# One bias product with the table stationary, a repeated row in the stores, and no identity product at the begin

### What is the reference?

```python
# block 1 (the stage that the change touches)
proj = rms_norm(x, pre_w) @ w_in            # 512 x 6152; 8 of the columns are gdn_a, gdn_b
gdn_qkv = silu(causal_depthwise_conv(gdn_qkv, conv_w))
g    = -exp(a_log) * softplus(gdn_a + dt_bias)
beta = sigmoid(gdn_b)
o_g  = gated_delta_rule_chunked(q_g, k_g, v_g, g, beta)
...
# block 2 (where the bias is used)
dist_bias = rel_bias[t5_bucket(arange(512))]      # rel_bias: 32 buckets x 4 heads
bias = dist_bias[max(qpos - kpos, 0)]             # per head
pd = softmax(where(causal, sd + bias, -1e30))
```

### What does the change do?

Three things. The four products with `relb` (the table of one head repeated over 128 columns) become one, whose stationary operand is the table itself (32 x 4) and whose result has four partitions, one per head; it stands after the narrow products instead of inside a later tile. VectorE copies the result to `far_row`, and the stores to DRAM read this one partition 128 times; `far` comes by a small transfer from the table. The identity product at the begin goes. Counts of the semaphores move accordingly.

```diff
@@ Memory
-        self.relb = at("relb", r4 + 57 * KB, [32, 4, P])
-        self.fw = at("fw", r4 + 60 * KB, [P, 4, 384])
+        self.far_row = at("far_row", r4 + 60 * KB, [4, 384])
@@ sync_program
+            sp.dma_start(m.far, t["rel_bias_2"][FARTHEST].partition_broadcast(P)).then_inc(s.small_in, 16)
@@ tensor_program
-    def warm(bank, us):
-        for _ in range(int(us * 2400 / (4 * T))):
-            pe.matmul(bank, ident, over4(ident), start=True, stop=True)
...
     pe.transpose(banks[2][:, 0:73], m.stage[0:73, :], ident[0:73, 0:73]).then_inc(s.cols_T, 1)
-    warm(banks[3], 1.2)
     pe.wait_ge(s.cols, 1)
...
     narrow(m.wab_s, banks[5]).then_inc(s.small_pe, 1)
+    pe.wait_ge(s.small_in, 16 * 10)
+    pe.matmul(banks[4][0:4, 0:384], m.rel, m.hot, start=True, stop=True).then_inc(s.cols_T, 1)
     tiles.to(112)
-    pe.wait_ge(s.small_dve, 10)
+    pe.wait_ge(s.small_dve, 9)
     narrow_rows(m.ab_sums, banks[6]).then_inc(s.small_pe, 1)
-    tiles.to(116)
-    pe.wait_ge(s.small_dve, 9)
-    pe.wait_ge(s.tile_a[0], 1)
-    pe.wait_ge(s.tile_a[1], 1)
-    for h in range(4):
-        p = pe.matmul(banks[2 + h][:, 0:384], m.relb[:, h, :], m.hot, start=True, stop=True)
-        if h == 3:
-            p.then_inc(s.small_pe, 1)
     tiles.to(133)
-    pe.wait_ge(s.small_dve, 18)
+    pe.wait_ge(s.small_dve, 17)
@@ scalar_program
     exponential(X, s.v_dve, 1, s.v_sig)
+    act.wait_ge(s.cols, 2)
+    for h in range(4):
+        act.dma_start(m.skew[h, 0:P * 384].rearrange("(o p m) -> o p m", o=1, p=P),
+                      m.far_row[h:h + 1, :].unsqueeze(1).broadcast_to([1, P, 384])).then_inc(s.skew_out, 16)
     act.wait_ge(s.small_pe, 3)
-    for h in range(4):
-        act.copy(m.fw[:, h, :], banks[2 + h][:, 0:384]).then_inc(s.small_act, 1)
-    act.wait_ge(s.small_act, 11)
-    for h in range(4):
-        act.dma_start(m.skew[h, 0:P * 384].rearrange("(p m) -> p m", p=P), m.fw[:, h, :]).then_inc(s.skew_out, 16)
-    act.wait_ge(s.small_pe, 4)
@@ vector_program
-    dve.tensor_copy(m.relb, m.rel.unsqueeze(2).broadcast_to([32, 4, P])).then_inc(s.small_dve, 1)
     dve.wait_ge(s.small_pe, 1)
     dve.tensor_copy(m.ab_sums, banks[5][0:64, :]).then_inc(s.small_dve, 1)
+    dve.wait_ge(s.cols_T, 2)
+    dve.wait_ge(s.cols, 1)
+    dve.tensor_copy(m.far_row, banks[4][0:4, 0:384]).then_inc(s.cols, 1)
...
-    dve.wait_ge(s.small_act, 11)
-    dve.tensor_copy(m.far, m.fw[:, :, 0]).then_inc(s.small_dve, 1)
```

More of the change, by code:

```diff
@@ L61, in bucket @@
     return np.where(dist < exact, dist, large)
+FARTHEST = int(bucket(np.array([255]))[0])
 def shape_constants():
@@ L382, in sync_program @@
         if n == 10:
-            sp.wait_ge(s.small_dve, 31)
+            sp.wait_ge(s.small_dve, 29)
             sp.dma_start(m.cums, m.cumT).then_inc(s.cum_out, 16)
@@ L530, in delta_decay @@
         else:
-            pe.wait_ge(s.small_act, 14)
+            pe.wait_ge(s.small_act, 10)
         pe.wait_ge(s.decay_in, 2 * i + 1)
@@ L539, in delta_q_sum @@
         else:
-            pe.wait_ge(s.small_dve, 13)
+            pe.wait_ge(s.small_dve, 12)
         pe.matmul(banks[6], mat["ones"], MT if i else tmp, start=True, stop=True).then_inc(s.delta_ps, 1)
@@ L547, in delta_k_sum @@
         else:
-            pe.wait_ge(s.small_act, 11)
+            pe.wait_ge(s.small_act, 7)
         pe.matmul(banks[5], mat["ones"], XT, start=True, stop=True).then_inc(s.delta_ps, 1)
@@ L636, in stick_v_rows @@
         else:
-            pe.wait_ge(s.small_act, 11)
+            pe.wait_ge(s.cols, 2)
         pe.wait_ge(s.tile_a[1], 4 * i + 3)
@@ L883, in tensor_program @@
     tiles.to(98)
-    pe.wait_ge(s.small_dve, 26)
+    pe.wait_ge(s.small_dve, 24)
     narrow(m.wf_s, banks[2]).then_inc(s.small_pe, 1)
     tiles.to(111)
-    pe.wait_ge(s.small_dve, 28)
+    pe.wait_ge(s.small_dve, 26)
     narrow_rows(m.f_sums, banks[6]).then_inc(s.small_pe, 1)
     tiles.to(138)
-    pe.wait_ge(s.small_dve, 30)
+    pe.wait_ge(s.small_dve, 28)
     for j in range(NT):
@@ L909, in diff_v_rows @@
         else:
-            pe.wait_ge(s.small_dve, 31)
+            pe.wait_ge(s.small_dve, 29)
         pe.wait_ge(s.tile_b[0], 3 * i + 2)
@@ L1325, in scalar_program @@
     tile_a(3)
-    act.wait_ge(s.small_dve, 14)
+    act.wait_ge(s.small_dve, 13)
     act.activation(m.sp_e, m.sp_z, ACT.Abs).then_inc(s.small_act, 1)
@@ L1621, in scalar_program @@
     tile_b(4)
-    act.wait_ge(s.small_dve, 29)
-    log_of_sigmoid(fe, fz, s.small_act, 15)
+    act.wait_ge(s.small_dve, 27)
+    log_of_sigmoid(fe, fz, s.small_act, 11)
     tile_b(5)
@@ L1885, in vector_program @@
     dve.wait_ge(s.mats_in, 16)
-    dve.wait_ge(s.small_in, 16 * 9)
+    dve.wait_ge(s.small_in, 16 * 10)
     dve.tensor_copy(m.ident_b, ident).then_inc(s.small_dve, 1)
@@ L1906, in vector_program @@
     least(X, PP, s.v_sig, 3, s.v_dve)
-    dve.wait_ge(s.small_dve, 11)
+    dve.wait_ge(s.small_dve, 10)
     dve.tensor_scalar(m.lam_c, m.lam_c, LAM_INIT, None, ALU.add).then_inc(s.small_dve, 1)
@@ L1910, in vector_program @@
     dve.tensor_copy(m.ab, banks[6][:, 0:32].rearrange("p (c n) -> p c n", c=4)).then_inc(s.small_dve, 1)
-    dve.wait_ge(s.small_dve, 13)
+    dve.wait_ge(s.small_dve, 12)
     dve.tensor_tensor(m.sp_z, m.ab[:, :, 0:4], m.dtb.unsqueeze(1).broadcast_to([P, 4, 4]), ALU.add).then_inc(s.small_dve, 1)
@@ L1920, in vector_program @@
     dve.tensor_scalar(m.be, m.be, 1.0, None, ALU.add).then_inc(s.small_dve, 1)
-    dve.wait_ge(s.small_dve, 16)
+    dve.wait_ge(s.small_dve, 15)
     dve.scalar_tensor_tensor(m.gates[:, :, 0, :].rearrange("p h c -> p c h"), m.sp_z, -1.0,
@@ L1924, in vector_program @@
     dve.reciprocal(m.gates[:, :, 1, :].rearrange("p h c -> p c h"), m.be).then_inc(s.small_dve, 1)
-    dve.wait_ge(s.small_act, 11)
-    dve.tensor_copy(m.far, m.fw[:, :, 0]).then_inc(s.small_dve, 1)
-    dve.wait_ge(s.small_act, 14)
-    dve.wait_ge(s.small_dve, 18)
+    dve.wait_ge(s.small_act, 10)
+    dve.wait_ge(s.small_dve, 17)
     dve.tensor_tensor(m.gates[:, :, 2, :], m.gates[:, :, 2, :], m.gates[:, :, 1, :], ALU.mult).then_inc(s.small_dve, 1)
@@ L1933, in delta_decay @@
         if i == 0:
-            dve.wait_ge(s.small_dve, 9)
-            dve.wait_ge(s.small_act, 14)
+            dve.wait_ge(s.small_dve, 8)
+            dve.wait_ge(s.small_act, 10)
         dve.wait_ge(s.delta_ps, 8 * i + 2)
@@ L2225, in vector_program @@
         dve.tensor_tensor(m.bias_w[:, h, 384:512], m.bias_w[:, h, 384:512], mat["causal"], ALU.add).then_inc(s.small_dve, 1)
-    dve.wait_ge(s.small_act, 15)
+    dve.wait_ge(s.small_act, 11)
     dve.tensor_tensor(m.wf_s[:, :, 32:40], m.wf.rearrange("p (k n) -> p k n", k=8), m.wf_s[:, :, 0:8].bitcast(F32), ALU.subtract).then_inc(s.small_dve, 1)
     dve.tensor_scalar(m.sg_bc, m.sg_bc, 1.0 - LAM_INIT, None, ALU.mult).then_inc(s.small_dve, 1)
-    dve.wait_ge(s.small_pe, 5)
+    dve.wait_ge(s.small_pe, 4)
     dve.tensor_copy(m.f_sums, banks[2][0:64, :]).then_inc(s.small_dve, 1)
     fz, fe = stat[:, 0:32].rearrange("p (t h) -> p t h", t=4), stat[:, 32:64].rearrange("p (t h) -> p t h", t=4)
+    dve.wait_ge(s.small_pe, 5)
+    dve.tensor_tensor(fz, banks[6][:, 0:32].rearrange("p (t h) -> p t h", t=4), m.bfb.unsqueeze(1).broadcast_to([P, 4, 8]), ALU.add).then_inc(s.small_dve, 1)
+    dve.wait_ge(s.small_act, 14)
+    dve.scalar_tensor_tensor(m.fl, fz, 0.0, fe, ALU.min, ALU.subtract).then_inc(s.small_dve, 1)
     dve.wait_ge(s.small_pe, 6)
[L2233 to L2236, removed]
     dve.tensor_scalar(m.cumT, banks[7][0:8, :], -1.0, None, ALU.mult).then_inc(s.small_dve, 1)
@@ L2254, in diff_max @@
         if i == 0 and r == 0 and part == 0 and n == 0:
-            dve.wait_ge(s.small_dve, 27)
+            dve.wait_ge(s.small_dve, 25)
         if r:
@@ L2511, in delta_gates @@
         else:
-            pool.wait_ge(s.small_dve, 20)
+            pool.wait_ge(s.small_dve, 18)
             pool.wait_ge(s.skew_out, 64)
```

### What did one profiled run look like?

The page is one execution under the profiler, slowest core; times in us unless marked ns, Lnnn a source line. Parts: engine busy times, 40 slices in busy tenths (PEclk is TensorE's granted clock), DMA queues, the critical chain, the costliest instruction groups (busy, mean ns, idle before and its releaser), DMA issues.

```text
span 1125.6 us, 15293 instructions
## 1 busy us (share of the span) xinstructions
PE 1108.7 (99%) x5869; PEld 898.2 (80%) x5869; DVE 548.7 (49%) x1167; ACT 577.9 (51%) x1066; POOL 438.1 (39%) x236
## 2 busy tenths in 40 slices
PE   8999999999999999999999999999999999999997
PEld 7777877878778888889777777779888888888886
DVE  3638869779575314134345445735211114544444
ACT  5546766767767752254455556645322234333333
POOL 4144234342351444545122332324544445544441
PEclk9899999999999999999999999999999999999999
DMA  9222122221231323633322222212333333322212
GB/s 258 67 76 56 39 75 57 57 68 46 57 94 38 87 89 106 212 88 78 95 58 57 77 75 95 75 57 76 112 94 94 96 107 116 113 94 94 94 56 75
DMA packets 140378, 97.25 MB, mean 86 GB/s; under 512 B 8865, under 2 KB 124938, under 8 KB 140306
## 3 DMA queue, kind: packets, MB, share of 16 engines
q1 hardware_dynamic: 136704, 91.09, 27.6%
q10 hardware_dynamic: 3602, 5.18, 1.4%
HBM read 93.35 MB, written 2.90 MB: 86 GB/s over the span
## 4 chain that ended last, share of the span: by engine, by line
PE 94%; DVE 3%; ACT 1%; issue 1%; POOL 1%; DMA 1%; SPq 0%; DVEq 0%; ACTq 0%
PE bank L433 31%; PE bank L1176 14%; PE bank L1158 14%; PE bank L462 6%; PE bank L828 4%; PE bank L837 4%; PE bank L853 4%; PE bank L1189 2%; PE bank L998 1%; PE bank L651 1%; PE bank L669 1%; PE bank L594 1%; PE bank L982 1%; PE bank L989 1%; PE bank L582 1%; PE bank L963 1%
## 5 line engine op out<-in xcount | busy, mean ns | idle before, releaser
L2461 POOL TENSOR_TENSOR ring<-raw_ring,ring 128x1024 fp32r<-128x1024 f32 x160 | 391.7, 2452 | 593.0 <-ACT ring L1202 593.0
L433 PE MATMUL bank<-hT,ring 128*128 128x512 f32 x1536 | 404.0, 407 | 1.3 <-POOL ring L2461 1.3
L433 PEld LDWEIGHTS bank<-hT,ring 128*128 128x128 f32 x1536 | 279.3, 189 | 67.7 <-issue 13.5
L1202 ACT CAST ring<-raw_ring 128x1024 fp32r<-128x1024 f32 x160 | 167.4, 1048 | 112.1 <-PE bank L1176 90.3
L1176 PE MATMUL bank<-ring,ring_u 128*128 128x512 f32 x672 | 154.0, 391 | 0.0
L1158 PE MATMUL bank<-hT,ring 128*128 128x512 f32 x672 | 152.5, 389 | 0.0
L1176 PEld LDWEIGHTS bank<-ring,ring_u 128*128 128x128 f32 x672 | 126.2, 188 | 27.6
L1158 PEld LDWEIGHTS bank<-hT,ring 128*128 128x128 f32 x672 | 126.1, 188 | 26.1
L2436 DVE TENSOR_TENSOR ring_u<-u,ring_u 128x1024 fp32r<-128x1024 f32 x32 | 81.1, 2540 | 75.0 <-ACT ring_u L1790 75.0
L2441 DVE TENSOR_TENSOR u<-u 128x512 f32<-128x512 f32 x32 | 22.9, 715 | 139.2 <-ACT u L1797 139.2
L1797 ACT ACTIVATE u<-bank 128x512 f32<-128x512 f32 x32 | 19.1, 598 | 115.3 <-PE bank L1158 108.4
(11 more groups left out here) (298 smaller groups left out, 1521.4 us busy)
## 6 DMA issues: line engine op xcount, KB each, us to landing
raw_ring<-in_w_in SPq DMA_DIRECT2D x144, 256.0 KB, 3.3
raw_ring<-in_w_up SPq DMA_DIRECT2D x64, 256.0 KB, 3.1
raw_ring<-in_w_down SPq DMA_DIRECT2D x64, 256.0 KB, 2.8
raw_ring<-in_w_out SPq DMA_DIRECT2D x32, 256.0 KB, 2.8
x<-in_x SPq DMA_DIRECT2D x4, 512.0 KB, 5.6
raw_ring<-in_w_branch_sb SPq DMA_DIRECT2D x8, 256.0 KB, 2.9
raw_ring<-in_w_branch_gdn SPq DMA_DIRECT2D x8, 256.0 KB, 3.2
x<-in_x ACTq DMA_DIRECT2D x4, 512.0 KB, 5.9
```

Source lines behind the costliest of these rows:

```text
L433: p = pe.matmul(bank, m.slab_k8(n % 4)[:, a, k, :], m.hT[:, b, k, :], start=term == 0, stop=term == 23)
L1202: act.copy(m.ring[:, q, 0, :], m.raw_ring[:, q, :]).then_inc(s.slab_hi[q], 1)
L2461: pool.tensor_tensor(m.ring[:, q, 1, :], m.raw_ring[:, q, :], m.ring[:, q, 0, :].bitcast(F32), ALU.subtract).then_inc(s.slab_lo[q], 1)
```

### What were the times without the change?

| what | value |
|---|---|
| median of three runs | 1124.35 us |
| profiled execution, span | 1125.6 us |
| TensorE busy | 1108.7 us, 99% |
| ScalarE, VectorE, GpSimd busy | 577.9, 548.7, 438.1 us |
| the four spread products (line 511) | 3.94 us, from 47.16 us |
| the gate products (line 518) | 0.73 us, from 57.14 us |

### What was predicted before the run?

TensorE was taken as the limit, busy almost without a gap from 38 to 60 us. From 1124.35 us, a gain of 3.7 gave 1120.65; 0.4 for partial loss of clock made it 1121.0 us, range 1119.2 to 1124.4.

### What happened to the run time?

Slower: a run takes 0.87% more time than it did.

The kernel after takes 1134.49 us, median of four runs (1134.04 to 1135.69), against 1124.23 us before: ratio 1.0087, 95% interval 1.0074 to 1.0099. It is slower by about 10 us, outside the range of the forecast and on the other side of it. (A ratio here can differ from the quotient of the two medians given beside it by up to 0.0006.)

What follows compares the result with a forecast made beforehand.

Steps and rivals of the forecast that it cites:

- The copies and the change of source of the stores lie in idle time: ScalarE before the gate products, idle for 5.15 us: its four copies and the stores' new source were put at no effect.
- TensorE reaches the gate products sooner, but they wait for the gates: TensorE could be there at 51.4 us; VectorE's gates come about 53.3, so the products start near 53.4 instead of 57.1.
- 3.7 us gained: Whole gain: gate products start near 53.4 instead of 57.1 us, and all that follows moves with them.
- clock term: TensorE, 47 to 60.5 us: low clock loses 3.4 us, about 0.8 inside the four spread products and 2.6 behind them.
- the 5.7 us by which TensorE was to be sooner: TensorE before the gate products: 3.1 us from fewer spread products plus 2.6 us of clock behind them.
- Dropping the identity product frees nothing: At the begin: the product ends at 8.7 us, before the transposes at 9.17 can start, so no gain.
- The way to the other side: Half-clock stretches at the begin and before the gate products cost 3.4 and 3.4 - 1.3 us, giving 1126.2; slower 0.08.

### Why was the prediction wrong?

**The main cause.** Each of the four stores to DRAM read one partition 128 times instead of 128 partitions once, and they went at about 27 GB/s. With this edit alone, in the kernel before, the time was 1137.2 us against 1125.7 (ratio 1.0096); with the rest of the change and stores of the same size read from 128 partitions (constants in place of the bias) it was 1123.3 us (ratio 0.9977). The difference of the two ratios of the change with and without the slow source, 1.0087 and 0.9977, is 1.1%, about 12 us.

**"The copies and the change of source of the stores lie in idle time": the step that failed.** The prediction put the change of source at nothing. I looked at where ScalarE issues the stores (idle for 5 us before the gate results) and not at how long an issue holds ScalarE when the transfers are slow. For the four copies the step held: with them gone and the stores read from 128 partitions, ScalarE read the gates at 53.6 us, right behind the gate products.

The four stores are 4 x 128 x 1536 bytes = 786 KB; at 27 GB/s that is 29 us of transfer. Four issues took 1.85 us before and 12.9 us after, so ScalarE read the gates at 63.0 us, 5.1 us later than before, although they had been there since 53.5. TensorE's next tile also started 5.1 us later than in the profile before. That profile holds a half-clock stretch worth 3.3 us, of which the timed executions of the kernel before (1124.0 to 1124.7 us) show little by their times; against these the delay is, as an estimate, 5.1 + 3.3 = 8.4 us, and with 1.4 us for the slower products behind the wait nearly the whole loss of 10 us. From the first issue at 50.1 us, 3.4 of the 12.9 us could be hidden ahead of the gates. The row of before that would have warned is the window of 54 to 56 us, 333 GB/s over all the transfer engines: a transfer of this size is cheap only at such a rate. The Trainium skill, "SBUF — State Buffer", section "Door 1: The DMA port swizzle", has partitions 0 to 3 behind a single port of about 27 GB/s. The trace agrees: 25 to 29 GB/s in every 2 us from 52 to 76 us, and from the first issue to the last landing 30.6 us. Worked out from the page's figure, as an estimate, the stores need 29 us.

**What the slow stores held up.** First the queue that issued them, hence ScalarE's cast, GpSimd's split and TensorE's next tile: TensorE stood for 10.7 us at 56 us, and the clock was at 1.2 of 2.4 GHz until 70 us, which made the next 52 products 13.5 us long in place of 12.1. With the source spread over 128 partitions this tile started 9.4 us sooner and took 1.4 us less, 10.8 of the 11.0 us between the two spans. Moving the issues to SyncE took this wait away (1.3 us left) and gave back only a part: 1131.0 us, since GpSimd then waited 12 us for the stores to land and the next weights came late. The slow transfer is the cause, not the queue alone.

**"TensorE reaches the gate products sooner, but they wait for the gates": right.** Forecast 53.4 us, measured 52.7, with 0.66 us of waiting for VectorE's last operation. The prediction had the chain behind the row sums finish 0.8 us later, by the time of the moved product. It did start later, by 1.0 us (VectorE's copy of the sums at 47.10 instead of 46.14), but the small addition behind it took 0.18 us where it had taken 1.09, so the chain was on time again; why it was shorter stays open.

**"3.7 us gained": some 2.5 us of it hung on a clock term read from a single execution.** The sum took 2.6 us from the granted clock of 0.71 and 0.76 in the page of before. With a full clock in the same kernel (the run with only the source changed) the four products took 2.84 us and the gate products began at 53.9 us, not 57.1: the change then gains 53.9 - 52.7 = 1.2 us. The split of the clock term was off too: by the same comparison 1.1 us of it lay inside the four products and 2.2 behind them, not 0.8 and 2.6, so some 0.4 us stood twice in the 5.7 us by which TensorE was to be sooner; the wait for the gates hid that. And the gain was taken off 1124.35 us, the median of executions that by their times (1124.1 to 1124.7) show little of the stretch, while the stretch was read from one of about 1127 us. The half-clock stretch is in some executions of the kernel before: its timed values run from 1123.75 to 1127.73 us on one chip, those near 1124.2 with a mean clock of 0.999 to 1.000 and those near 1127.6 with 0.996, while nine runs with the four products gone and the stores spread lie between 1122.84 and 1123.84. So the assumed cause, the spread products, fits, but no run took them away alone, and the gain by the clock is an average over executions; in all 0.23% (0.13% to 0.33%), about 2.6 us where 3.7 was forecast.

**"Dropping the identity product frees nothing": right.** The transposes start at 9.2 us in the profiles of both kernels (at 9.4 with that product alone dropped, in a profile with a half-clock stretch there), and without that product alone the ratio is 1.0000 (0.9988 to 1.0012).

**The way to the other side** was named as two half-clock stretches, 1126.2 us. A stretch did come, but as a consequence of the 10.7 us wait, and costing 1.4 us; at the begin the kernel after had none, though two of the six profiles without the identity product have one, which cost 0.3 and 0.6 us. The wait before the gate products was 0.66 us, not 2, and brought no stretch. A slow transfer wasn't among the ways named.

### What carries over to other kernels?

Price a transfer by the partitions that it reads, not by its bytes or its number of rows alone: repeating one row out of one partition made a cheap-looking store up to twelve times as long to land (24.9 us for 2.1). Here the cheap place for repetition was the four spread products, 2.84 us at full clock. If one wants one product only, the source of a store should lie on partitions four apart: four such partitions, each read 32 times, were enough for 1123.7 us. The bias itself stored in that way, for which each row would have to stand on several partitions, was not run, and neither were four rows on such partitions with each store reading one of them. When a transfer gets slower, look at three things that may wait: the engine that issues it, the reader or the next writer of its memory, and the transfers queued behind it. And before a gain by the clock goes into a sum, see whether the low clock is in the usual execution or only in the profiled one: by the spread of the timed values, and by a profiled span that is longer than their median.

### What did the runs show of the hardware?

- An issue isn't free of the transfer: of four stores that read one partition, the first took 0.59 us to issue and the last 7.19 us, while the transfer engines moved 27 GB/s; read from 128 partitions each took 0.36 to 0.48 us. On SyncE it was the same (0.59 to 7.68 us).
- Stores that read four neighbouring partitions went at 25 to 26 GB/s, four partitions at a distance of four at 99 to 101 GB/s, for the same bytes and repeats.
- A high share of busy transfer engines isn't a high rate: 0.80 to 0.93 with 25 to 29 GB/s where each store read one of the partitions 0 to 3, 0.92 with 333 GB/s out of 128, and 0.27 with 101 GB/s out of four that lie apart.
- Behind a wait of 10.7 us TensorE's granted clock was at 0.50 until 3 us into the next products. With the four products of 32 rows it fell in two profiles of three (0.74 from 47 to 60 us, 0.82 from 51 to 60 us, 1.00 in the third); without them it stayed at 0.99 to 1.00 from 47 to 60 us in all five. What else decides it in one execution and not in the next stays open.
